# Three moves in a fused layer step: the samples' head products, the gated heads' transposes, and two key sums

**Profile.** The page is one execution under the profiler, slowest core; times in us unless marked ns, Lnnn a source line. Parts: engine busy times, 40 slices in busy tenths (PEclk is TensorE's granted clock), DMA queues, the critical chain, the costliest instruction groups (busy, mean ns, idle before and its releaser), DMA issues. The chain is left out here.

```text
span 406.4 us, 6562 instructions
## 1 busy us (share of the span) xinstructions
PE 381.4 (94%) x2530; PEld 207.1 (51%) x2530; DVE 216.6 (53%) x437; ACT 152.7 (38%) x334; POOL 73.5 (18%) x60
## 2 busy tenths in 40 slices
PE   6999998999999999998899999879999999999784
PEld 5445543444444344464444567655655556564461
DVE  2988899966965574485521535832222313221194
ACT  4744311335454473447321555212231212222053
POOL 0004646400600000000000000350313233211100
PEclk9899999999999999999999999989999999999998
DMA  8994978764132257710199996999999999995395
GB/s 280 377 299 139 328 215 254 262 208 146 65 123 86 105 156 202 246 71 2 38 355 410 409 417 211 390 371 388 407 409 409 412 409 408 400 402 234 128 367 209
DMA packets 42467, 109.18 MB, mean 269 GB/s; under 512 B 7880, under 2 KB 8648, under 8 KB 42432
## 3 DMA queue, kind: packets, MB, share of 16 engines
q1 hardware_dynamic: 36288, 95.31, 64.1%
q0 software_dynamic: 5856, 12.81, 8.3%
q10 hardware_dynamic: 288, 0.59, 0.5%
HBM read 100.00 MB, written 16.94 MB: 288 GB/s over the span
## 5 line engine op out<-in xcount | busy, mean ns | idle before, releaser
L1700 PE MATMUL bank<-weights_split,tokens_split 128*128 128x512 f16 x576 | 132.6, 381 | 3.0 <-DVE tokens_split L1121 1.6
L1700 PEld LDWEIGHTS bank<-weights_split,tokens_split 128*128 128x128 f16 x576 | 54.8, 98 | 72.6 <-issue 9.4
L693 POOL TENSOR_TENSOR big<-big,middle 128x1536 f32<-128x1536 f32 x8 | 28.4, 3547 | 72.7 <-DMA middle<-sample_q 37.0
L2072 PE MATMUL bank<-big,tokens_split 128*64 128x256 f32 x320 | 38.4, 395 | 0.4 <-ACT tokens_split L1035 0.3
L1577 DVE TENSOR_TENSOR middle<-bank,middle 128x128 f32<-128x128 f32 x16 | 4.7, 292 | 54.3 <-ACT middle L1040 54.3
L743 POOL DMA_INDIRECT expert_rows<-weights_split,middle x16 | 16.0, 1002 | 76.3 <-PE bank L2058 50.4
L2072 PEld LDWEIGHTS bank<-big,tokens_split 128*64 128x64 f32 x320 | 22.8, 141 | 13.2 <-issue 2.7
L1134 DVE SCALAR_TENSOR_TENSOR weights_split<-middle,weights_split 128x1024 f16<-128x1024 f32 x16 | 25.6, 1624 | 1.4 <-ACT weights_split L798 1.2
L905 ACT ACTIVATE middle<-bank 128x128 f32<-128x128 f32 (+3 forms) x32 | 13.9, 434 | 32.3 <-PE bank L1794 32.2
L1040 ACT ACTIVATE middle<-bank 128x128 f32<-128x128 f32 x16 | 4.4, 278 | 55.7 <-PE bank L2072 55.7
L709 POOL DMA_DIRECT2D h_rows<-middle x5 | 2.7, 542 | 119.2 <-ACT middle L995 119.2
(11 more groups left out here) (218 smaller groups left out, 575.7 us busy)
## 6 DMA issues: line engine op xcount, KB each, us to landing
big<-in_w_gate SPq DMA_DIRECT2D x10, 1024.0 KB, 11.8
big<-in_w_up SPq DMA_DIRECT2D x10, 1024.0 KB, 15.9
big<-in_w_down SPq DMA_DIRECT2D x10, 1024.0 KB, 17.8
middle<-in_w_in SPq DMA_DIRECT2D x16, 512.0 KB, 6.7
big<-in_cache_win_k SPq DMA_DIRECT2D x24, 256.0 KB, 4.4
middle<-in_cache_win_v SPq DMA_DIRECT2D x24, 256.0 KB, 4.4
big<-in_w_out SPq DMA_DIRECT2D x8, 512.0 KB, 7.3
big<-expert_rows SPq DMA_DIRECT2D x8, 512.0 KB, 8.2
```

The costliest lines, as they stand in the source:

```text
L693: nc.gpsimd.tensor_tensor(prod[:, :, :], kring[:, b % 2], qb[:, b % 2, :].unsqueeze(1).to_broadcast([P, NPAT, W]), ALU.mult).then_inc(prod ...
L1700: ins = T.matmul(out, (hT if rows is None else rows)[:, high_low, k if rows is None else k - 4, tokens], wg[:, place, part, k, columns], s ...
L2072: ins = T.matmul((ptb, ovb)[b][e * CAP:(e + 1) * CAP, 0:2 * FE], xT[:, b, k, e * CAP:(e + 1) * CAP], places[slot][:, 0:2, e, k * FE:(k + 1 ...
```

**Starting point.**

- median of 3 runs: 408.63 us (408.22 to 409.97)
- profiled execution, its own time: 408.46 us
- its span: 406.4 us
- TensorE (PE) busy: 381.4 us, 94%
- VectorE (DVE) busy: 216.6 us, 53%
- ScalarE (ACT) busy: 152.7 us, 38%
- GpSimd (POOL) busy: 73.5 us, 18%
- mean granted TensorE clock: 0.989 of full speed

**Task.**

```python
h = rmsnorm(x, ln1_g)
u, va, q, k, v = project(h, w_in, pos)            # 1024 -> 5 x 512, rotary on q and k
a_out = u * (causal_spatial_weight(w_s) @ rmsnorm(va, g_v) + b_s)     # "sgu": gated heads
b_out = merged softmax attention, windows (128,1), (512,4), (2048,16)  # samples: over cached keys and values
x = x + concat(a_out, b_out) @ w_out
x = x + hier_moe(rmsnorm(x, ln2_g))               # top 1 of 4 groups, top 2 of 8 experts
y = rmsnorm(x, lnf_g)                             # outputs: y, and the new k, v and vn rows
```

**Change tried.**

1. TensorE computes the first half of the second tile's output (`project_out(1, 0)`) ahead of the samples' head products (`fin`) and of the samples' gated-head transposes, instead of behind them.
2. The gated heads of prompt tiles 0, 1 and 2 are turned behind tasks 29, 30 and 31 (before: 28, 29, 30), and tile 3 behind the last task's whole body, directly after tile 2, on all three engines.
3. VectorE sums the product of sample 4 where that of sample 5 was summed, and that of sample 5 behind `va(1)`.

```diff
-TURN_AFTER = {28: ("sgu", 0), 29: ("sgu", 1), 30: ("sgu", 2), 31: ("sgu", 3)}
+TURN_AFTER = {29: ("sgu", 0), 30: ("sgu", 1), 31: ("sgu", 2)}
@@ ScalarE, behind the tasks
+            turn_head("sgu", NT - 2)
             high_att(NT - 2)
             act.wait_ge(fin_ready, 1)
@@ VectorE, after rope("k", t)
-                if t < 3:
+                if t < 2:
                     sum_prod(2 + t)
-            sum_prod(5)
+            sum_prod(4)
@@ VectorE, after va(t) and split_low(3, t)
+                if t == 1:
+                    sum_prod(5)
                 if t == 0:
                     own_scores()
@@ VectorE, behind the tasks
+            low_head("sgu", NT - 2)
             left(dve, ("u", NT - 1))
             V.tensor_tensor(us, us, tmp8, ALU.mult).then_inc(sgu_s_ready, 1)
@@ TensorE, behind the tasks
+            turn_head("sgu", NT - 2)
             project_out(0, 0, range(4, KD))
+            project_out(1, 0)
             pe.wait_ge(heads_masked, 1)
             for c in range(4):
                 ins = T.matmul(fin[:, c * NS:(c + 1) * NS], masked[:, c * P:(c + 1) * P], bind4, start=True, stop=True)
             ins.then_inc(fin_ready, 1)
             pe.wait_ge(sgu_s_ready, 1)
             turns(("sgu", NT - 1), quarter(uu[0:NS, 4]))
-            project_out(1, 0)
             project_out(2, 0)
             wait_turned_out(pe, ("sgu", NT - 1))
             pe.wait_ge(fin_copied, 1)
```

**Predicted.** TensorE, nearly always busy, was taken to bound both places. From 408.63 us, 3.2 us for the later third projection was added and 1.3 us for the early gain taken off: about 410.5 us, range 408.4 to 412.2.

**After the run.** The edit cost 0.62% of the run time.

The changed kernel took 411.62 us (median, 410.10 to 412.75) against 408.86 us for the kernel before beside it: a ratio of 1.0062, 95% interval 1.0035 to 1.0089, or 2.8 us slower. The profiled execution of the changed kernel took 410.82 us and spans 408.8 us.

What follows compares the result with a forecast made beforehand.

Steps and rivals of the forecast that it cites:

- The wait that was removed: Behind the tasks: the samples' head products no longer stand 1.55 us waiting for VectorE's masked heads.
- The add behind the head products: Behind the tasks: the third tile's projection waits for VectorE's first add, starting near 209.0 instead of 205.84, 3.2 us later.
- The pair of turns: Behind the tasks: tile 3's turn waits for both copies of tile 2's from their shared bank, about 1.7 us.
- The turn missing from task 28: At task 28: no turn there any more, which saves 0.5 us ahead of the head products.
- The key sums: Early, at the va projection: the weight split no longer stands behind a 1.74 us sum; TensorE gains about 1.3 us.
- The later products of GpSimd and loads of keys: Early: GpSimd's product and the loads behind it come some 8 us later, taken to have slack.
- The later expert weights: First expert loads start later, but their queue ran dry for about 5 us near 245 us, which should absorb that.
- The strongest case for the other side: VectorE's add free in time: only removed wait, saved turn and early gain count, about 407.0 us; chance of faster 0.10.

**Why the prediction was right, and the term it lacked.**

The main cause: moving the second tile's product ahead of the samples' head products made the kernel 5.3 us slower, with the rest of the change in place (411.62 us with the move, 406.35 us with it alone undone). The rest, the later turns and the moved key sums, made it 2.6 us faster than the kernel before (408.93 us beside that run). The result, 2.8 us slower, is the difference, to within 0.1 us between the two sets of times.

- **The wait that was removed.** The prediction held that the head products' wait of 1.55 us for VectorE would go, and it went. Yet it would have gone without the move: with the move undone and the rest kept, the heads were masked while TensorE waited 1.56 us at the second of two transposes of gated heads done back to back, and the products ran without an idle time in the trace. The move paid for a gap that another part of the change had closed.
- **The add behind the head products.** The prediction held that the third tile's projection would stall, since VectorE's first add stands in its program behind the low part of the head products, and TensorE needs the bank it empties. The chain that ended last runs through that add, and TensorE waited 3.33 us for it. From the first head product to the add's end the prediction counted 4.66 us, taken from the trace before; it took 4.6. What it did not name is what fills this time: the low part was done at 203.78, and the weight split that also stands ahead of the add kept it from starting until 206.24. With the add alone moved ahead of all this, the kernel took 406.14 us, 5.5 us less than the changed kernel. This is the cause shown.
- **The pair of turns.** Two tiles of gated heads are now transposed back to back through one bank. The wait between them was estimated at 1.7 us and measured 1.56. On balance it costs next to nothing, as it takes the place of the wait of 1.55 us: the kernel with the move undone and the one with the add put ahead both have it, and took 406.35 and 406.14 us.
- **The turn missing from task 28.** No tile is transposed behind that task any more, which was estimated to save 0.5 us and measured 0.44. The sum left out that one more transpose now stands behind the tasks, 0.63 us of work.
- **The key sums.** Summing two products later was estimated to save 1.3 us, though the rows it was read from give 1.5 (65.95 + 5.2 = 71.15, against 72.64). With the sums alone moved the kernel took 407.43 us against 408.93, and its trace is 1.50 us shorter there. The prediction named one reason for the break in TensorE's work, the sum that stood ahead of a weight split. The split also took 2.64 us beside GpSimd's product and 1.22 us where the product came later, so it ended earlier by more than its earlier start. The later products of GpSimd and loads of keys took nothing visible back.
- **The later expert weights.** The prediction let the later first loads be absorbed by a dry stretch of their queue. They were issued 2.9 us later in the changed kernel and also in the one with the add moved, which was the fastest kernel here, so they are not the main cost.
- **The term that was missing: the clock.** The sum had the third projection 3.2 us late by the stall and 1.3 us early by the key sums, 1.9 us late in all. Free of the 0.68 us by which the two traces differed at the start, it was 1.83 us late. What the sum did not have is that TensorE, idle for 3.33 us, went on at 0.50 of its clock: twelve matmuls took 4.36 us instead of 2.75, 1.6 us more. With 24 matmuls of no use in the wait, the clock held, and the median was 410.04 us. That term takes the 410.5 us of the prediction to about 412.1; 411.62 us was measured.

That 1.9 fits 1.83 so well is partly luck. The sum left out the 0.63 us of the further transpose. Against this it wrote 209.0 for the end of the add where its own terms give 208.83, put the wait between the two transposes 0.14 us too long, and put the gain of the key sums 0.2 us too small; together these make up most of it. It also gave slower a chance of 0.48 and the same 0.42 without saying where one begins: its whole range, up to 412.2 us, lies within 1% of the kernel before, and so does the result, 0.6% above it and clear of noise.

The strongest case for the other side, an add that is free in time, was put at 407.0 us. The three terms it names (1.55, 0.5 and 1.3 us) would give 405.3; 407.0 is reached only with the 1.7 us of the pair of turns. The kernel with the add moved is that case, at 406.14 us.

Farther down, the two traces differ by chance as well. The first pair of experts' matmuls took 5.36 us at half clock in the trace before and 3.67 us in the changed one; this made up 1.7 us of the lag, until TensorE waited 1.32 us for weights of the last pair, whose last load but one was issued at 346.75 instead of 344.27. At the end of the span the lag was 2.4 us.

**What to carry to other kernels.**

Before work on one engine is moved ahead of a short task, look where the consumer of what was moved stands in its own engine's program: if it stands behind the short task's last step, the move delays the bank it should empty, here by 3.33 us to save 1.55. Price an idle time of TensorE with what may follow it: the first matmuls behind 3.33 us ran at half clock here, and so they did behind 1.55 us in one of two traces. And let each part of a bundled change be judged alone: the moved key sums gained about 1.5 us, with the later turns 2.6, and the moved product lost 5.3. With the add moved as well the whole gained 2.8 us, no more than without the moved product (406.14 and 406.35 us).

**What the runs showed of the hardware.**

- After an idle time of 3.33 us TensorE went on at 0.50 of its clock, from 207 to past 210 us; with the wait filled but for 0.59 us it kept 1.00. The length of an idle time does not settle it alone: behind the same 1.55 us, twelve matmuls took 2.76 us at full clock in the kernel before and 4.05 us, mostly at 0.50, in the kernel with the key sums alone moved. Near the end of the kernel the same eight matmuls took 3.67 us behind 2.42 us of idle time in the trace before, and 5.27 us behind 2.56 us in the changed one. The Trainium skill, "TensorE: Matmul & The Clock Gate", Part 1, says that the clock gate's idle state passes half of the pulses, 1.2 GHz, and its busy state 2.4 GHz. The trace agrees on the two levels, with 0.50 and 1.00 granted.
- The weight split on VectorE took 2.64 us while GpSimd multiplied keys and 1.22 us when it did not. In the kernel before, the product ended at 70.19 (66.75 + 3.44) and the split at 71.27 (68.63 + 2.64), 1.1 us later, about the time it needs alone: it looks as if it had waited for the product. If so, the moved sum helped twice, by its own 1.74 us and by starting the product later. The Trainium skill, "SBUF — State Buffer", section "Who interferes with whom", says that a VectorE instruction with two inputs in SBUF contends with a GpSimd instruction that reads SBUF. The trace agrees, with 2.64 against 1.22 us; no run here took the product away alone.
